# A third raw weight buffer, another pairing of heads, and reordered first and last stages in a two-layer encoder

### What is the reference?

```python
def layer(x, pe, pos, l, attend, recur, lw):
    h = rmsnorm(x, norm_mix)
    z = h @ w_in                                   # 1024 x 8208
    qa, ka, va, qg, kg, vg, rg, ag, ga, gb = jnp.split(z, idx, axis=-1)
    qa, ka = rope_partial(qa), rope_partial(ka)    # 8 attention heads of 2 x 64
    lam = exp(sum(lq1 * lk1)) - exp(sum(lq2 * lk2)) + lam_init
    oa = rmsnorm(attend(qa, ka, va, lam), a_subln) * (1.0 - lam_init)
    g = jax.nn.log_sigmoid(ag @ w_ga2 + b_ga) / G_NORMALIZER
    og, S = recur(qg * G_DK ** -0.5, kg, vg, g)    # 4 GLA heads, chunks of 64
    og = rmsnorm(og, g_norm) * jax.nn.silu(rg)
    mixed = jax.nn.sigmoid(ga) * (oa @ w_pa) + jax.nn.sigmoid(gb) * (og @ w_pb)
    x = x + mixed @ w_o
    h = rmsnorm(x, norm_ffn)
    x = x + (jax.nn.silu(h @ w_f1) * (h @ w_f3)) @ w_f2       # inner width 2816
    h = rmsnorm(x, norm_ple)
    x = x + jax.nn.sigmoid(h @ w_ple_gate) * (pe @ w_ple)
    return x, ka, va, S

y_prompt, y_sample = rmsnorm(xp, final_norm), rmsnorm(xs, final_norm)
```

### Which lines change?

There are four parts. The raw weights get a third buffer, so that a unit waits for the unit three before it, and a unit is one transfer instead of two. Mixing iteration j works on GLA head `GLA_OF[j]` and gate columns `GATE_OF[j]` instead of j. At the start, x is transposed before anything else, its copy, high and low part alternate by chunk, the squares of the second half of x come later, and the lambda work moves into mixing tiles 2 to 6 of the first iteration. In the last layer's gate tiles, chunk m of x is weighted by ScalarE, transposed by TensorE after the next tile, and copied to the token layout; rstd is computed per token, on three columns, and applied to the token layout.

```diff
+GLA_OF = (1, 2, 0, 3)
+GATE_OF = (1, 3, 0, 2)
+RAW = 3
-    w_raw = sb("w_raw", [P, 2, KC, UW])
+    w_raw = sb("w_raw", [P, RAW, KC, UW])
...
+        def slot_free(tb, c):
+
+            n = tb // 2 + c
+            if n >= RAW:
+                sp.wait_ge(lo_ready, 2 * (n - RAW + 1) + CREDIT_TILE)
+            return n % RAW
+
         def unit(tb, c, src, row0, nrow, col0):
 
-            sp.wait_ge(lo_ready, tb + (2 * c + CREDIT_TILE - 2))
-            for r in range(0, nrow, nrow // 2):
-                sp.dma_start(w_raw[:, c % 2, r:r + nrow // 2, :],
-                             src[:, bass.ds(row0 + r, nrow // 2), bass.ds(col0, UW)]).then_inc(raw_in[c % 2], 16)
+            i = slot_free(tb, c)
+            sp.dma_start(w_raw[:, i, 0:nrow, :], src[:, bass.ds(row0, nrow), bass.ds(col0, UW)]).then_inc(raw_in[i], 16)
...
-                unit(tb, 3, w_in, l * KC, KC, j * UW + C_VG)
+                unit(tb, 3, w_in, l * KC, KC, GLA_OF[j] * UW + C_VG)
...
-                unit(tb, 6, w_in, l * KC, KC, j * UW + C_GA)
-                unit(tb, 7, w_in, l * KC, KC, j * UW + C_GB)
+                unit(tb, 6, w_in, l * KC, KC, GATE_OF[j] * UW + C_GA)
+                unit(tb, 7, w_in, l * KC, KC, GATE_OF[j] * UW + C_GB)
...
             if l == 0:
-                first, first8 = base(l, 0, MIX_N, 0)
-                hi(first, first8, 0, KC)
-            for m in range(KC if l == 0 else 0):
-                act.wait_ge(x_ready, l * 24 + m + 1)
-                norm_chunk(l, 0, m, R_MIX)
-            if l == 0:
-                hi(first, first8, 1, KC)
+                square_tokens(0)
+                act.wait_ge(consts_in, 16)
+                act.wait_ge(par_ready, 1)
+                first = base(l, 0, MIX_N, 0)
+                for m in range(KC):
+                    if m == 3:
+                        hi(first, 0, KC)
+                    act.wait_ge(x_ready, m + 1)
+                    norm_chunk(l, 0, m, R_MIX)
+                hi(first, 1, KC)
+                square_tokens(1)
...
+                    if l == DEPTH - 1 and j + t:
+                        m = j * PLE_N + t - 1
+                        if m:
+                            y_copy(nc.scalar.copy, act, m - 1, y_copied)
+                        act.wait_ge(x_ready, (l + 1) * 24 + m + 1)
+                        nc.scalar.activation(xw[:, m, :], xT[:, m, :], ACT.Copy, scale=parT[:, R_FIN + m:R_FIN + m + 1]).then_inc(y_weighted, 1)
...
-        steps = Steps(act, act_rms, 3 * DEPTH, 1)
-        rms(rstd[:, :], X[0], 1.0 / D, rstd_ready, steps, norm_sum, 3 * DEPTH + 1)
-        for t in range(3):
-            act.wait_ge(y_trans, t + 1)
-            nc.scalar.copy(x_tok[0:rows(t), t, 0:512], X[2 * t][0:rows(t), :]).then_inc(y_copied[1], 1)
+        act.wait_ge(x_ready, DEPTH * 24 + KC)
+        nc.scalar.activation(last_sq[:, :], xT[:, KC - 1, :], ACT.Square).then_inc(last_squared, 1)
+        act.wait_ge(norm_sum, 3 * DEPTH + 1)
+        nc.scalar.activation(y_rstd[:, :], X[0][:, 0:3], ACT.Ln, scale=1.0 / D, bias=cst[:, K_EPS:K_EPS + 1]).then_inc(y_rstd_steps, 1)
+        act.wait_ge(y_rstd_steps, 1)
+        nc.scalar.activation(y_rstd[:, :], y_rstd[:, :], ACT.Exp, scale=-0.5).then_inc(y_rstd_ready, 1)
...
             for m in range(KC):
+                    dve.wait_ge(x_trans, m + 1)
+                    nc.vector.tensor_copy(xT[:, m, :], X[m % 4][:, 0:T]).then_inc(x_ready, 1)
+                    if m == 0:
+                        dve.wait_ge(par_trans, 1)
+                        tt(parT[:, :], X[4][:, 0:NPAR], cst[:, K_GS:K_GS + NPAR], ALU.mult).then_inc(par_ready, 1)
+                        dve.wait_ge(par_ready, 1)
+                    else:
+                        lo_chunk(l, 0, m - 1, R_MIX)
+                    if m == 4:
+                        lo(first, 0, KC)
...
+        def y_transposes(m):
+
+            pe.wait_ge(y_weighted if m < KC - 1 else y_last, m + 1 if m < KC - 1 else 1)
+            if m >= 3:
+                pe.wait_ge(y_copied, 2 * min(m - 2, KC - 2))
+            for i in range(3):
+                out = X[5] if m == KC - 1 and i == 1 else X[3 + m % 3]
+                last = nc.tensor.transpose(out[0:rows(i), i * P:(i + 1) * P], xw[:, m, i * P:i * P + rows(i)], ident)
+            last.then_inc(y_trans, 1)
...
         pe.wait_ge(consts_in, 16)
-        pe.wait_ge(lam_in, 64)
-        nc.tensor.transpose(X[5][0:DH, 0:4 * DEPTH], lrow[:, :], ident[0:4 * DEPTH, 0:4 * DEPTH]).then_inc(lam_trans, 1)
...
-            if m == 3:
+            if m == 0:
                 pe.wait_ge(par_in, 112)
...
+                    if l == DEPTH - 1 and j + t:
+                        y_transposes(j * PLE_N + t - 1)
...
-        norm_sums(3 * DEPTH + 1)
-        for c in range(KC):
-            pe.wait_ge(y_ready, c + 1)
-            half, m = c // 4, c % 4
-            for t in range(3):
-                last = nc.tensor.transpose(X[2 * t + half][0:rows(t), m * P:(m + 1) * P], xT[:, c, t * P:t * P + rows(t)], ident)
-                if m == 3:
-                    last.then_inc(y_trans, 1)
+        for i in range(3):
+            c = slice(i * P, i * P + rows(i))
+            mm(X[0][0:rows(i), i:i + 1], ssq[:, c], ones[:, 0:1], start=True, stop=False)
+            last = mm(X[0][0:rows(i), i:i + 1], last_sq[:, c], ones[:, 0:1], start=False, stop=True)
+        last.then_inc(norm_sum, 1)
+        y_transposes(KC - 1)
```

More of the change, by code:

```diff
@@ L166, in encoder @@
     c5 = sb("c5", [P, DEPTH, 5])
+    nlam = sb("nlam", [P, DEPTH])
+    lexp = sb("lexp", [P, 2, DEPTH])
+    lprod = sb("lprod", [DH, 2, DEPTH])
+    lamT = sb("lamT", [DH, 4, DEPTH])
+    lrow = sb("lrow", [4 * DEPTH, DH])
     ssq = sb("ssq", [P, T])
@@ L213, in encoder @@
     a_sum = sqt
+    agT = p_s[0:RANK, :]
+    o_sq = kcT[:, :, :].rearrange("p a b -> p (a b)")[:, 2 * PAST - T:]
     a_pk = [ssq[:, 0:CH], ssq[:, CH:2 * CH]]
@@ L234, in encoder @@
         p_lo = sb("p_lo", [P, KC, T], F32R, where=where)
+        xw = sb("xw", [P, KC, T], where=where)
+        last_sq = sb("last_sq", [P, T], where=where)
+        y_rstd = sb("y_rstd", [P, 3], where=where)
     with ExitStack() as where:
@@ L237, in encoder @@
         par = sb("par", [NPAR, P], where=where)
[L238 to L242, removed]
         x_sq = sb("x_sq", [P, 6, D // 2], where=where)
@@ L249, in encoder @@
     X = [ctx.enter_context(nc.psum_tensor(f"X{i}", [P, 512], F32)) for i in range(6)]
-    raw_in = [sem("raw_in0"), sem("raw_in1")]
+    raw_in = [sem(f"raw_in{i}") for i in range(RAW)]
+    qg_in = sem("qg_in")
     consts_in = sem("consts_in")
@@ L355, in encoder @@
     xsum_ready = sem("xsum_ready")
-    y_ready = sem("y_ready")
+    y_weighted = sem("y_weighted")
+    y_last = sem("y_last")
+    last_squared = sem("last_squared")
+    y_sums_clear = sem("y_sums_clear")
+    y_rstd_steps = sem("y_rstd_steps")
+    y_rstd_ready = sem("y_rstd_ready")
+    y_done = sem("y_done")
+    y_second = sem("y_second")
     y_trans = sem("y_trans")
-    y_copied = [sem("y_copied_dve"), sem("y_copied_act")]
+    y_copied = sem("y_copied")
+    y_copied_late = sem("y_copied_late")
     dve_pro, dve_sum, dve_mix = sem("dve_pro"), sem("dve_sum"), sem("dve_mix")
@@ L374, in rows, with y_copy @@
         return TS if tile == 2 else P
+    def y_copy(copy, eng, m, done):
+        eng.wait_ge(y_trans, m + 1)
+        src, c = X[3 + m % 3], slice(m * P, (m + 1) * P)
+        copy(x_tok[:, 0:2, c], src[:, 0:2 * P].rearrange("p (a b) -> p a b", a=2)).then_inc(done, 1)
+        copy(x_tok[0:TS, 2, c], src[0:TS, 2 * P:3 * P]).then_inc(done, 1)
     def halves(ap, h):
@@ L389, in _ @@
             sp.dma_start(x_tok[0:TS, 2, c], x_s[:, c]).then_inc(x_in[half], 16)
+        def slot_free(tb, c):
[3 more added lines that the diff above has]
+            return n % RAW
         def unit(tb, c, src, row0, nrow, col0):
-            sp.wait_ge(lo_ready, tb + (2 * c + CREDIT_TILE - 2))
-            for r in range(0, nrow, nrow // 2):
-                sp.dma_start(w_raw[:, c % 2, r:r + nrow // 2, :],
-                             src[:, bass.ds(row0 + r, nrow // 2), bass.ds(col0, UW)]).then_inc(raw_in[c % 2], 16)
+            i = slot_free(tb, c)
+            sp.dma_start(w_raw[:, i, 0:nrow, :], src[:, bass.ds(row0, nrow), bass.ds(col0, UW)]).then_inc(raw_in[i], 16)
         def qk_unit(tb, l, j):
-            sp.wait_ge(lo_ready, tb + (CREDIT_TILE - 2))
+            i = slot_free(tb, 0)
             for half, col in enumerate((C_QG, C_KG)):
-                sp.dma_start(w_raw[:, 0, :, half * P:(half + 1) * P],
-                             w_in[:, bass.ds(l * KC, KC), bass.ds(j * P + col, P)]).then_inc(raw_in[0], 16)
+                sp.dma_start(w_raw[:, i, :, half * P:(half + 1) * P],
+                             w_in[:, bass.ds(l * KC, KC), bass.ds(GLA_OF[j] * P + col, P)]).then_inc(raw_in[i] if half else qg_in, 16)
         for l in range(0, DEPTH):
@@ L414, in _ @@
                 unit(tb, 2, w_in, l * KC, KC, j * UW + C_Q)
```

(179 more changed lines are left out.)

39 lines of the change are left out of this document (14 added, 25 removed).

### What did one profiled run look like?

The page is one execution under the profiler, slowest core; times in us unless marked ns, Lnnn a source line. Parts: engine busy times, 40 slices in busy tenths (PEclk is TensorE's granted clock), DMA queues, the critical chain, the costliest instruction groups (busy, mean ns, idle before and its releaser), DMA issues.

```text
span 1429.6 us, 24105 instructions
## 1 busy us (share of the span) xinstructions
PE 1369.6 (96%) x9750; PEld 1326.4 (93%) x9750; DVE 896.6 (63%) x1455; ACT 620.7 (43%) x1043; POOL 279.9 (20%) x321
## 2 busy tenths in 40 slices
PE   6999989999999999999999999888999999999996
PEld 4999988899999999999989899888999999999995
DVE  3868647487666555555777585556775655555454
ACT  3454533546634333333445445334484343333332
POOL 1505031050023000022550231203200500001232
PEclk9999999999999999999999999999999999999998
DMA  7756598664444544444566559975534444454441
GB/s 165 133 119 139 106 107 112 130 139 135 145 139 150 156 147 148 154 146 161 125 117 110 121 134 113 117 99 117 133 125 161 140 151 153 148 157 134 152 150 44
DMA packets 194154, 190.62 MB, mean 133 GB/s; under 512 B 9046, under 2 KB 191132, under 8 KB 194044
## 3 DMA queue, kind: packets, MB, share of 16 engines
q1 hardware_dynamic: 188848, 180.58, 53.9%
q0 software_dynamic: 2688, 7.35, 1.4%
q10 hardware_dynamic: 2508, 1.16, 0.3%
HBM read 180.40 MB, written 8.65 MB: 132 GB/s over the span
## 4 chain that ended last, share of the span: by engine, by line
PE 75%; DMA 12%; DVE 9%; ACT 1%; issue 1%; POOL 0%; SPq 0%; DVEq 0%; POOLq 0%; ACTq 0%
PE big L1255 22%; PE big L1257 21%; PE big L1256 21%; DMA w_raw<-in_w_in 12%; DVE w_lo L849 3%; PE X L1541 1%; PE X L1434 1%; DVE ssq L1005 1%; DVE a_msk L996 1%; PE X L1297 1%; PE X L1466 1%; ACT w_hi L552 1%; PE X L1284 0%; DMA lrow<-in_lambda_k 0%; PE X L1384 0%
## 5 line engine op out<-in xcount | busy, mean ns | idle before, releaser
L1255 PE MATMUL big<-x_hi,w_hi 128*128 128x320 f32 x1856 | 590.7, 318 | 15.1 <-DVE z L939 12.8
L1256 PE MATMUL big<-x_lo,w_hi 128*128 128x320 f32 x1856 | 579.4, 312 | 0.0
L1257 PE MATMUL big<-x_hi,w_lo 128*128 128x320 f32 x1856 | 578.9, 312 | 0.0
L849 DVE TENSOR_TENSOR w_lo<-w_raw,w_hi 128x1024 fp32r<-128x1024 f32 (+1 forms) x328 | 418.6, 1279 | 165.4 <-ACT w_hi L552 163.4
L552 ACT CAST w_hi<-w_raw 128x1024 fp32r<-128x1024 f32 (+1 forms) x328 | 330.4, 1035 | 237.1 <-DMA w_raw<-in_w_in 135.3
L1255 PEld LDWEIGHTS big<-x_hi,w_hi 128*128 128x128 f32 x1856 | 354.1, 191 | 21.2 <-DVE z L939 14.3
L1256 PEld LDWEIGHTS big<-x_lo,w_hi 128*128 128x128 f32 x1856 | 354.1, 191 | 1.3
L1257 PEld LDWEIGHTS big<-x_hi,w_lo 128*128 128x128 f32 x1856 | 353.9, 191 | 0.0
L478 POOL TENSOR_TENSOR sqt<-xT 128x320 f32<-128x320 f32 x48 | 48.0, 999 | 604.8 <-DVE xT L1206 422.5
L1255 PE MATMUL big<-h_hi,w_hi 128*128 128x320 f32 x352 | 108.8, 309 | 0.0
L1257 PE MATMUL big<-h_hi,w_lo 128*128 128x320 f32 x352 | 108.6, 308 | 0.0
(11 more groups left out here) (250 smaller groups left out, 1932.0 us busy)
## 6 DMA issues: line engine op xcount, KB each, us to landing
w_raw<-in_w_in SPq DMA_DIRECT2D x128, 512.0 KB, 8.5
w_raw<-in_w_f SPq DMA_DIRECT2D x120, 512.0 KB, 4.4
w_raw<-in_w_pa SPq DMA_DIRECT2D x16, 512.0 KB, 4.5
w_raw<-in_w_pb SPq DMA_DIRECT2D x16, 512.0 KB, 3.9
w_raw<-in_w_o SPq DMA_DIRECT2D x16, 512.0 KB, 4.0
w_raw<-in_w_ple_gate SPq DMA_DIRECT2D x16, 512.0 KB, 4.7
w_raw<-in_w_f SPq DMA_DIRECT2D x16, 384.0 KB, 3.5
k_raw<-in_cache_k SPq DMA_DIRECT2D x8, 256.0 KB, 10.4
```

What stands on the lines that cost most here:

```text
L849: tt(w_lo[:, t % 4, 0:nk, :], w_raw[:, (t // 2) % 2, 0:nk, (t % 2) * P:(t % 2 + 1) * P], w_hi[:, t % 4, 0:nk, :].bitcast(F32), ALU.subtrac ...
L1255: mm(out, wh, xh[:, k0 + k, :], start=start and k == 0, stop=False)
L1256: mm(out, wh, xl[:, k0 + k, :], start=False, stop=False)
L1257: last = mm(out, wl, xh[:, k0 + k, :], start=False, stop=stop and k == nk - 1)
```

### How fast was the old version?

| what | value |
|---|---|
| median of 3 runs | 1424.36 us |
| profiled execution | 1431.38 us |
| its span | 1429.6 us |
| TensorE busy | 1369.6 us (96%) |
| VectorE, ScalarE, GpSimd busy | 63%, 43%, 20% |
| three matmul groups of x with weights | 590.7, 579.4, 578.9 us |
| granted clock, mean | 0.983 |
| memory read, written | 180.40 MB, 8.65 MB |
| time on the chain that ended last | PE 75%, DMA 12%, DVE 9% |

### What was predicted before the run?

The prediction took TensorE, busy for 96% of the span, to bound the kernel; 1424.4 - 6 (start) - 16 (weight stream) - 2.5 (end) gave about 1400 us, with 1389 to 1411 us in 8 of 10 cases.

### Faster or slower?

Change in run time: -3.0%.

The kernel after takes 1380.59 us (median of 4 runs, 1380.11 to 1382.09) against 1424.69 us before: a ratio of 0.9702, 95% interval 0.9687 to 0.9717, 44.1 us less. The forecast was 1400 us with a range of 1389 to 1411. Its direction was right, its size was too small. The profiled execution of before lies 7 us above the median of before, so the two traces differ by a little more (1429.6 - 1378.5 = 51.1 us) than the runs.

What follows compares the result with a forecast made beforehand.

Steps and rivals of the forecast that it cites:

- 6 at the start: Start of the kernel: transposing x first, with copy, high and low part interleaved, gains about 6 us.
- 16 from the weight stream: Mixing stage: a third buffer removes 16 of the 21.5 us TensorE waits, taken as mostly late weights.
- 2.5 at the end: End of the kernel: 5.5 us saved on the serial chain, less probably 3 us for moved transposes; net 2.5 us.
- The pairing of heads: Mixing: the other pairing only moves addresses and rows; nothing counted for it.
- the first weight tile near 15 us: Start: with x first and its parts interleaved, this tile begins near 15 us instead of 20.84 us.
- the parameters, needed after the first transpose: Start: parameters, now needed after one transpose, keep the first weight tile from beginning earlier than near 15 us.
- the lambda work "costs little": First mixing tiles: the lambda work moves into them and costs little there; no separate size given.
- The saving at the tail: End: one chunk is left of the serial chain; squares and last transposes take perhaps 3.5 us, saving 5.5.
- the price of the transposes between gate tiles: Last gate tiles: 21 moved transposes cost TensorE at most 4 us, probably 3.
- strongest way to a slower kernel: Mixing: deeper prefetch collides with cache traffic, doubling 21.5 us; gate tiles wait for ScalarE: about 1432 us; slower 0.02.

### Why the predicted gain was too small

The prediction expected some 24 us: 6 at the start, 16 from the weight stream, 2.5 at the end.

**The main cause: the third raw weight buffer.** Added alone to the kernel before, it took 1423.7 us to 1385.9 us, 37.9 us, where the whole change gained 44.1. With the whole change but only two buffers, the gain was 9.6 us (1424.1 to 1414.5 us). The prediction named the right mechanism, late weight units that hold up VectorE and ScalarE and through them TensorE, and counted 16 us for it. That is the term that failed, for two reasons.

*Waits left out.* The prediction added the 12.8 us in which TensorE waited for VectorE to read results to the 8.7 us of waiting for ScalarE's attention copies, and took 16 of the 21.5 us. It left out, and gave no reason, the 10.8 us in which TensorE waited for the last VectorE step of the attention maps. They came from the same cause: with the third buffer alone, 1.5 us of them are left, 0.5 us of the waits for results and none of those for the copies. VectorE takes the next tile's weight split in order, ahead of that step, so a late unit appears under whatever name stands next in the program. The sum was 32.3 us, and 30.3 of it went.

*The clock behind the waits.* The prediction had no term for it. In the kernel before, the 10 us that follow the first idle time of layer 0's iteration 2 (216 to 226 us) had a granted clock of 0.83, partly the lower level of 1.2 GHz instead of 2.4. That iteration took 15.9 us more than the same one after the change; 10.2 us of it were idle time and 5.7 us longer busy time, with a mean granted clock of 0.94. Over the whole program, the kernel with only the third buffer added had TensorE busy for 1353.3 us instead of 1369.6 us, for the same 9,750 matmuls: 16.3 us besides the idle time. (Both figures, and the waits, are of single profiled executions, whose spans differ by 47.2 us; that of the kernel before was 7 us over its median, so the waits and the clock together come to more than the 37.9 us of the medians.) The Trainium skill, "TensorE: Matmul & The Clock Gate", section "HAM oscillation — how this bites in real kernels", describes this in another kernel: each wait for the next slice of an operand sends the engine back to its cold clock, so that the work after the wait starts slow. The traces agree, with a granted clock of 0.94 and 0.90 in the two stalled iterations and 1.00 in the same ones after the change.

**The pairing of heads: no gain was counted, and none is shown.** With three buffers the kernel took 1384.4 us with the new pairing and 1380.5 us with the old one on the same chip; with two buffers 1414.5 and 1414.7 us. The reason given, that it only moves addresses, was wrong: units from one block of columns are slower (median 12.5 us against 6.7 us for the others in the kernel after), and the pairing decides which iteration they fall in. With three buffers it takes the last waits out of iteration 2 and puts a later first unit at the turn between the layers: the stretch from the end of layer 0's mixing to the end of layer 1's first mixing iteration took 447.8 us with it and 442.3 us with the old pairing. In separate measurements it was the other way, 1380.6 us with the new pairing and 1382.0 us with the old one, so that whether the new pairing is a loss stays open.

**The start: 6 us were expected, and less came.** The prediction put the first weight tile near 15 us instead of 20.84 us. In the timeline of the kernel after it begins at 17.09 us:

```profile
10.58 0.38 PE L1369 MATMUL X<-cst,par 70*128 70x70 f32 x1 [2.96 <-DMA par<-in_final_norm]
...
10.75 6.41 PE L1365 MATMUL X<-cst,x_tok 128*128 128x128 f32 x21
...
17.09 0.63 PE L1329 MATMUL big<-x_hi,w_hi 128*128 128x320 f32 x1
```

The prediction said that the parameters, needed after the first transpose, keep it from being earlier; that wait was 3.0 us long. What it did not add up is the row between: TensorE transposes the other seven chunks of x for 6.4 us after the parameters, and the first weight tile follows them without a wait. The step that the lambda work "costs little" in the mixing tiles failed outright: TensorE waits 2.8 us for the lambda products there, because VectorE does them behind the rotation of the keys. The clock after the earlier start is lower, too (0.83 in the stretch from 32.5 to 42.5 us, where the kernel with only the third buffer shows 1.00 from 36.6 to 46.6 us); why is not known. Against that kernel, the matmuls of the GLA decay, which follow the first weight tile, begin 26.50 - 22.41 = 4.1 us earlier, but the first iteration ends only 107.35 - 106.47 = 0.9 us earlier.

**The end: 2.5 us were expected, and about 3.5 came.** The saving at the tail and the price of the transposes between gate tiles were forecast as 5.5 and 3 us. From the last addition to x to the end of the span took 1429.6 - 1414.2 = 15.4 us before and 9.5 us after, 5.9 us less; a gate tile grew from 4.59 to 4.93 us, 2.4 us for seven: 3.5 us net. The tail in the timeline of the kernel after:

```profile
1368.54 0.49 DVE L1295 TENSOR_TENSOR xT<-xT,gs 128x320 f32<-128x320 f32 x1
...
1369.91 0.35 PE L1651 MATMUL X<-cst,ssq 128*128 128x1 f32 x2 [2.63 <-ACT last_sq L874]
...
1371.29 0.26 ACT L876 ACTIVATE y_rstd<-X,cst 128x3 f32<-128x3 f32 x1 [1.53 <-PE X L1652]
...
1371.99 0.69 DVE L1310 TENSOR_SCALAR x_tok<-x_tok,y_rstd 128x896 f32<-128x896 f32 x1 [2.02 <-ACT y_rstd L878]
...
1373.81 0.52 SPq L481 DMA_DIRECT2D out_y_sample<-x_tok  x1
```

From the start of the last addition to x to the last store's issue, the sum of squares, the rsqrt on three columns and the scaling of the finished rows take 5.3 us. This step held. What the start and the end are each worth in the runs was not tried alone. Start, end and single transfers together gave 1385.9 - 1380.5 = 5.4 us with three buffers and the old pairing, and 9.4 us with two.

The prediction's strongest way to a slower kernel, a collision of the deeper prefetch with cache loads and stores while the gate tiles wait for ScalarE, is not seen: with the third buffer alone iterations 1 and 3 took 75.6 to 75.7 us, and in the kernel after TensorE waited 0.3 us for the weighting in the gate tiles. The time given for that way, about 1432 us, does not follow from its own terms either: with the waits doubled and only the start gained it is 1424.4 + 21.5 - 6, about 1440 us.

### What carries over to other kernels?

When engines take weights in order ahead of other work, add up all waits in the stretches where transfers run late, whatever tile they name, and compare one iteration's length with that of an undisturbed one: here 91.6 and 99.7 us against 75.7 us said at once what the table of waits hid. Price a stall of TensorE with the slow matmuls that follow it, not with its idle time alone. If single transfers are slower than the mean demand, one more buffer absorbs a run of them, though not one transfer moves faster; the Trainium skill, "Trainium Kernel Development and Optimization", section "Best Practices", advises to double-buffer, and here two buffers left 38 us that a third one took.

### What did the runs show of the hardware?

Loads of the same size run at rates that depend on what they read, down to the columns of one matrix. The kernel after loads 1 MB units from several matrices (median us to landing at the end of each line):

```profile
w_raw<-in_w_f SPq DMA_DIRECT2D x60, 1024.0 KB, 5.1
w_raw<-in_w_in SPq DMA_DIRECT2D x56, 1024.0 KB, 11.9
```

These times hold queueing too. By their own time (landing minus the later of issue and the landing before, rough where transfers overlap) the units of `w_in` from the third block of 256 columns in each 1,024 took 12.2 us at the median before and 12.5 us after, those from the other blocks 8.5 and 6.7 us (the units made of two blocks of 128 columns are left out). The plainest pair is the whole change with two buffers, once with each pairing: the two gate units of iteration 3 of layer 0 took 9.5 and 9.8 us from the fourth block and 14.3 and 15.5 us from the third. With three buffers and the old pairing, where more transfers are in flight at once, this measure tells the blocks apart less well (10.5 against 7.7 us, and 7.7 against 7.7 us in the second execution). The rows of `w_in` are 32,832 bytes apart. The Trainium skill, "DMA: Bandwidth & Descriptors", section "Latency and other measured facts", tells of copies that run at half the rate when rows lie 4 MiB apart instead of 512 KiB, and that a padding of 192 bytes does not help; it calls the mechanism an inference. Here the rows lie 64 bytes off 32 KB. No run changed that distance, so that why one block of columns is slower than its neighbours stays open.
